# Input loaded first, modulation pairs regrouped over VectorE and TensorE, early splits of three late weights moved

### What does this kernel compute?

```python
c_act = jax.nn.silu(c)
mod = c_act @ w_ada[l] + b_ada[l]
shift1, scale1, gate1, shift2, scale2, gate2 = jnp.split(mod[:, None, :], N_MOD, axis=-1)
h = rmsnorm(x, norm1_w[l]) * (1.0 + scale1) + shift1
p = h @ w_in[l]
...
merged = (g_na * (o_na @ w_proj_na[l]) + g_gla * (o_gla @ w_proj_gla[l])
          + g_hg * (o_hg @ w_proj_hgrn[l]))
x = x + gate1 * (merged @ w_out[l])
h = rmsnorm(x, norm2_w[l]) * (1.0 + scale2) + shift2
ff = (jax.nn.silu(h @ w_ffn_gate[l]) * (h @ w_ffn_up[l])) @ w_ffn_down[l]
x = x + gate2 * ff
```

### What does the change do?

Input x is loaded ahead of every weight. Modulation matrices 0 and 1 come ahead of weight 0 and are reduced by VectorE before the norm is there; VectorE also makes the high part of weight 0. TensorE sums the pairs (2,3), (4,5) and (6,7), between the products that need only the high part of a chunk and those that need its low part. VectorE scales and splits the chunks two at a time. The later modulation matrices take other places in the stream and in VectorE's order. Pieces that need no split no longer hold up the loop of splits, and the splits of the first up pieces move: the low parts of the second and third are made at the first out piece.

```diff
--- before.py
+++ after.py
@@ -98,16 +98,16 @@
 
 
 NADA1, NADA = 8, 24
-ADA_PE = (0, 1, 3, 4, 6, 7)
-ADA_PAIR = {0: 0, 3: 1, 6: 2}
-STREAM = [("w", 0)] + [("ada", e) for e in range(NADA1)] + [("w", 1)] + [("ada", e) for e in range(8, 11)]
-STREAM += [("w", 2)] + [("ada", e) for e in range(11, 15)] + [("w", n) for n in (3, 4, 5, 6)] + [("ada", 15), ("w", 7), ("w", 8)]
-STREAM += [("ada", 16), ("ada", 17), ("w", 9), ("ada", 18), ("w", 10), ("ada", 19)] + [("w", n) for n in range(11, 16)]
+ADA_PE = (2, 3, 4, 5, 6, 7)
+ADA_PAIR = {2: 0, 4: 1, 6: 2}
+STREAM = [("ada", 0), ("ada", 1), ("w", 0)] + [("ada", e) for e in range(2, NADA1)] + [("w", 1)] + [("ada", e) for e in range(8, 11)]
+STREAM += [("w", 2)] + [("ada", e) for e in range(11, 14)] + [("w", n) for n in (3, 4, 5, 6)] + [("ada", 14), ("w", 7), ("w", 8), ("w", 9)]
+STREAM += [("ada", 15), ("ada", 16), ("w", 10), ("ada", 17), ("ada", 18), ("ada", 19)] + [("w", n) for n in range(11, 16)]
 STREAM += [("ada", 20), ("w", 16), ("ada", 21), ("w", 17), ("ada", 22), ("w", 18), ("w", 19), ("ada", 23)]
 STREAM += [("w", n) for n in range(20, NP)]
 
 
-ADA_OUT = {8: 1.1, 9: 1.2, 10: 1.3, 11: 1.4, 12: 1.5, 13: 1.6, 14: 1.7, 15: 6.9, 16: 7.2, 17: 7.3, 18: 8.9, 19: 9.9,
+ADA_OUT = {8: 1.1, 9: 1.2, 10: 1.3, 11: 1.4, 12: 1.5, 13: 1.6, 14: 6.9, 15: 7.5, 16: 8.8, 17: 8.9, 18: 9.4, 19: 9.7,
            20: 15.1, 21: 16.1, 22: 16.8, 23: 17.5}
 
 
@@ -137,11 +137,11 @@
 
         _ahead = {7: 2, 12: 2, 13: 3, 14: 3, 19: 2, 20: 3}.get(_e[1], 1) if _e[1] <= P_G[0] else 3
         if _e[1] in P_UP[1:4]:
-            _ahead = _e[1] - P_PR[3 + _e[1] - P_UP[0]] if _e[1] < P_UP[3] else _e[1] - P_OUT[0]
-        SPLIT_AT.append(max(_e[1] - _ahead, _from))
+            _ahead = _e[1] - (P_PR[-1] if _e[1] == P_UP[1] else P_OUT[0])
+        SPLIT_AT.append(0 if _e[1] in RAW_ONLY else max(_e[1] - _ahead, _from))
         _free.append((_e[1] + 1, _k))
     elif _e[1] < NADA1:
-        _free.append((_e[1] / NADA1, _k))
+        _free.append((_e[1] / NADA1 - (_e[1] < 2), _k))
     else:
         assert _from <= ADA_OUT[_e[1]]
         _free.append((ADA_OUT[_e[1]], _k))
@@ -166,7 +166,7 @@
 
 NTH_DVE = [sum(SLOT[("w", q)] == SLOT[("w", n)] and low_split(q) > 0 for q in range(n + 1)) for n in range(NP)]
 NTH_POOL = [sum(SLOT[("w", q)] == SLOT[("w", n)] and low_split(q) < COLS and q not in RAW_ONLY for q in range(n + 1)) for n in range(NP)]
-LOW_AT = [min(a + 1, n) for n, a in enumerate(SPLIT_AT)]
+LOW_AT = [P_OUT[0] if n in P_UP[1:3] else min(a + 1, n) for n, a in enumerate(SPLIT_AT)]
 
 
 PG_USES = (["rs"] + [f"st{c}" for c in range(6)] + ["base"] + [f"lv{l}" for l in range(NL)]
@@ -211,7 +211,7 @@
 def low_ahead(p):
 
     if p in P_OUT:
-        return 0
+        return P_UP[2] - P_OUT[0] if p == P_OUT[0] else 0
     return 3 if p in P_PR[:-1] else 0 if p == P_PR[-1] else 2 if p == P_NQ[0] or p >= NA_AT + NA_STEPS - 2 else 0
 
 
@@ -478,7 +478,7 @@
                     if name == "gates":
                         sp.wait_ge(unit_done, UNITS_TO[P_PR[-1]])
                         sp.wait_ge(mg_ready, 2)
-                if s == 1:
+                if s == 0:
                     for k in range(4):
                         sp.dma_start(XT[:, 2 * k:2 * k + 2, :], xt[:, 2 * k:2 * k + 2, :]).then_inc(x_bias_ld[k], 16)
                 if e == ("ada", NADA1):
@@ -787,6 +787,8 @@
                 pe.wait_ge(sum_read, ADA_PAIR[n] + 1)
                 if ADA_PAIR[n]:
                     pe.wait_ge(mod_read, ADA_PAIR[n])
+                else:
+                    pe.wait_ge(rstd1, 1)
                 for j in range(4):
                     last = pe.matmul(PM[:, j:j + 1], ROWS_IN[:, j * P:(j + 1) * P], PICK, start=True, stop=True)
                 last.then_inc(mod_done, 1)
@@ -824,17 +826,14 @@
                 pe.matmul(PM[:, h * HALF:(h + 1) * HALF], ONES, RSTD[:, h * HALF:(h + 1) * HALF], start=True, stop=True
                           ).then_inc(sq_used, 1)
             pe.wait_ge(c_ready, 1)
-            modulation_sums(0)
-            pe.wait_ge(rstd1, 1)
-            modulation_columns(0)
             weights(0)
             for k in range(KD):
+                first_products(k, False)
                 if k + 2 in ADA_PAIR:
                     modulation_sums(k + 2)
-                first_products(k, False)
+                first_products(k, True)
                 if k + 2 in ADA_PAIR:
                     modulation_columns(k + 2)
-                first_products(k, True)
             pe.wait_ge(mod_read, len(ADA_PAIR))
 
             for p in range(NP):
@@ -927,7 +926,6 @@
             own(act, F(CSIG[:, :], CB[:, :], ACT.Sigmoid), csig)
             act.wait_ge(param_in, 3)
             own(act, F(LB[:, 0, :], LB[:, 0, :], ACT.Exp), param_out)
-            high_part(0)
             own(act, F(SM[:, 46:47], EP[:, 1:2], ACT.Ln), csig)
 
             for k in range(KD):
@@ -955,12 +953,11 @@
                     act.wait_ge(mod_done, ADA_PAIR[n])
                 F(ROWS_IN[:, :], PG[:, 0:HALF], ACT.Copy).then_inc(sum_read, 1)
 
-            modulation_rows(0)
             for k in range(KD):
                 act.wait_ge(xs_ready, k + 1)
                 F(HS[:, k, :], XT[:, k, :], ACT.Identity, bias=MOD[:, k:k + 1]).then_inc(h_hi, 1)
-                if k + 2 in ADA_PAIR:
-                    modulation_rows(k + 2)
+                if k + 1 in ADA_PAIR:
+                    modulation_rows(k + 1)
                 if k == 5:
                     high_part(1)
 
@@ -1219,7 +1216,7 @@
                     act.wait_ge(h2_ready, KD)
                     act.sem_inc(pm_free, 1)
                     preload(ACT.Silu)
-                if p in [P_NQ[0]] + P_OUT[:-1]:
+                if p in P_NQ + P_OUT[:-1]:
                     continue
                 while high < NP and SPLIT_AT[high] <= p:
                     high_part(high)
@@ -1267,13 +1264,11 @@
 
             def modulation(e):
 
-                if e in ADA_PAIR:
+                if e:
                     dve.wait_ge(mod_done, ADA_PAIR[e] + 1)
                     two = lambda ap, at: ap[:, at:at + 16].rearrange("p (h e) -> p e h", e=8)[:, e:e + 2, :]
                     own(dve, tt(two(MOD, 0), PM[:, 0:4].rearrange("p (e h) -> p e h", h=2), two(PRM, PC_BADA), ALU.add), mod_read)
-                n = 2 if e in ADA_PAIR else 1
-                if e not in ADA_PE or e in ADA_PAIR:
-                    step(stt(SCL[:, 0, e:e + n], MOD[:, 8 + e:8 + e + n], 1.0, PRM[:, PC_N1 + e:PC_N1 + e + n], ALU.add, ALU.mult))
+                step(stt(SCL[:, 0, e:e + 2], MOD[:, 8 + e:10 + e], 1.0, PRM[:, PC_N1 + e:PC_N1 + e + 2], ALU.add, ALU.mult))
 
 
             lb, lg = LB[:, 0, :], PRM[:, PC_LB:PC_LB + 8]
@@ -1291,23 +1286,27 @@
                 o = OM[:, :, v]
                 step(ts(o, o, CK[:, CK_MB + v:CK_MB + v + 1], None, ALU.mult))
                 step(stt(o, LB[:, 1, 0:4], CK[:, CK_MA + v:CK_MA + v + 1], o, ALU.mult, ALU.add))
+            ada_rows(0)
+            ada_rows(1)
+            dve.wait_ge(raw_ld[slot_of(0)], 16 * NTH_LOAD[("w", 0)])
+            dve.tensor_copy(high_cols(0, 0, COLS), RAW[slot_of(0)][:, :]).then_inc(hi_done, 1)
             low_part(dve, 0)
+            modulation(0)
             dve.wait_ge(rstd1, 3)
 
             def scaled_chunk(k):
 
-                if k not in ADA_PE:
-                    ada_rows(k)
-                modulation(k)
+                if k in ADA_PAIR:
+                    modulation(k)
                 own(dve, stt(XT[:, k, :], XT[:, k, :], SCL[:, 0, k:k + 1], RSTD[:, :], ALU.mult, ALU.mult), xs_ready)
 
-            scaled_chunk(0)
-            for k in range(KD):
-                if k + 1 < KD:
-                    scaled_chunk(k + 1)
-                dve.wait_ge(h_hi, k + 1)
-                own(dve, stt(HS[:, KD + k, :], XT[:, k, :], MOD[:, k:k + 1], HS[:, k, :].bitcast(F32), ALU.add, ALU.subtract), h_lo)
-                if k == 6:
+            for k in range(0, KD, 2):
+                scaled_chunk(k)
+                scaled_chunk(k + 1)
+                for j in (k, k + 1):
+                    dve.wait_ge(h_hi, j + 1)
+                    own(dve, stt(HS[:, KD + j, :], XT[:, j, :], MOD[:, j:j + 1], HS[:, j, :].bitcast(F32), ALU.add, ALU.subtract), h_lo)
+                if k == 4:
                     low_part(dve, 1)
             dve.wait_ge(cst_ld, 16)
             step(dve.tensor_copy(MASK[:, :, :], CSTG[:, CC_LEV:CC_LEV + NL * P].rearrange("p (l t) -> p l t", t=P)))
@@ -1527,13 +1526,12 @@
                     for e in range(8, 14):
                         ada_rows(e)
                     low_part(dve, P_F[0])
-                    ada_rows(14)
                 if p == P_GK0:
                     low_part(dve, P_GV0)
-                    ada_rows(16)
-                    ada_rows(17)
+                    ada_rows(15)
                 if p == P_GK1:
                     low_part(dve, P_GV1)
+                    ada_rows(18)
                     ada_rows(19)
                 if p == P_NV[1]:
```

(5 more changed lines are left out.)

### What does the profiler show before the change?

How to read it: one execution, slowest core, us unless ns; L and a number is a source line. 1 busy time by engine, 2 the same in 40 slices (tenths; PEclk the granted TensorE clock), 3 DMA queues, 4 the chain that set the end, 5 groups by cost and what they waited for, 6 DMA issues and landing times.

```text
span 607.9 us, 9519 instructions; the slowest of 8 cores (595.5 to 607.9 us)
## 1 busy us (share of the span) xinstructions
PE 558.3 (92%) x3780; PEld 490.2 (81%) x3780; DVE 403.8 (66%) x614; ACT 320.6 (53%) x414; POOL 12.4 (2%) x11
## 2 busy tenths in 40 slices
PE   3869798999999979999999999899989969999995
PEld 1248797888877778899999999688988859999884
DVE  4067766477666655487677954655779348888894
ACT  5543343333325363664734336667896167878871
POOL 0000000000000000002021100000000000000000
PEclk9979898999999989999999999899999997999998
DMA  8966885302120713307233049998589997999900
GB/s 251 331 186 187 263 275 210 138 10 71 35 70 10 256 47 139 139 1 222 88 116 139 9 140 291 344 325 314 170 323 293 342 333 273 327 341 333 360 22 35
DMA packets 21940, 117.90 MB, mean 194 GB/s; under 512 B 2168, under 2 KB 6664, under 8 KB 9096
## 3 DMA queue, kind: packets, MB, share of 16 engines
q1 hardware_dynamic: 21896, 117.30, 57.3%
HBM read 116.76 MB, written 0.53 MB: 193 GB/s over the span
## 4 chain that ended last, share of the span: by engine, by line
PE 71%; DVE 9%; DMA 9%; ACT 6%; issue 4%; SPq 1%; DVEq 0%; ACTq 0%
PE BANK L587 47%; DMA RAW<-in_stream 5%; PE PG L688 5%; DMA XT<-in_xt 3%; DVE RAW L1264 3%; PE PM L699 3%; DVE LO L537 2%; ACT HI L920 2%; PE PG L712 2%; PE BANK L610 2%; PE PG L733 2%; PE PG L760 2%; PE PG L734 2%; PE BANK L644 1%; PE PV L769 1%
## 5 line engine op out<-in xcount | busy, mean ns | idle before, releaser
L537 DVE TENSOR_TENSOR LO<-RAW,HI 128x2048 fp32r<-128x2048 f32 (+1 forms) x73 | 164.3, 2262 | 31.4 <-ACT HI L920 24.4
L587 PE MATMUL BANK<-HI,HS 128*128 128x256 f32 x880 | 165.2, 289 | 7.8 <-ACTq L996 4.3
L920 ACT ACTIVATE HI<-RAW 128x2048 fp32r<-128x2048 f32 (+1 forms) x73 | 137.9, 1895 | 32.0 <-DMA RAW<-in_stream 22.6
L587 PEld LDWEIGHTS BANK<-HI,HS 128*128 128x128 f32 x880 | 139.4, 195 | 10.4 <-ACTq L996 4.7
L587 PE MATMUL BANK<-LO,HS 128*128 128x256 f32 x440 | 125.6, 285 | 0.0
L587 PE MATMUL BANK<-HS,HI 128*128 128x512 f32 (+1 forms) x384 | 111.7, 369 | 2.4 <-DVE LO L537 2.4
L587 PEld LDWEIGHTS BANK<-LO,HS 128*128 128x128 f32 x440 | 85.7, 195 | 0.0
L587 PEld LDWEIGHTS BANK<-HS,HI 128*128 128x128 f32 x384 | 70.3, 190 | 13.0 <-DVE LO L537 2.6
L587 PE MATMUL BANK<-HS,LO 128*128 128x512 f32 (+1 forms) x192 | 70.1, 365 | 0.0
L587 PE MATMUL BANK<-HI,H2H 128*128 128x256 f32 x168 | 49.6, 295 | 4.6 <-DVE LO L537 4.6
L1264 DVE CUSTOM_DVE_ANT_0 RAW<-RAW,CB 128x1024 f32<-128x1024 f32 x36 | 44.1, 1225 | 12.6 <-DMA RAW<-in_stream 11.5
(11 more groups left out here) (269 smaller groups left out, 828.3 us busy)
## 6 DMA issues: line engine op xcount, KB each, us to landing
RAW<-in_stream SPq DMA_DIRECT2D x100, 1024.0 KB, 8.0
XT<-in_xt SPq DMA_DIRECT2D x4, 1024.0 KB, 15.8
BIAS<-in_bias SPq DMA_DIRECT2D x8, 320.0 KB, 9.6
RAW<-in_stream SPq DMA_DIRECT2D x2, 512.0 KB, 5.4
G<-gate_rows SPq DMA_DIRECT2D x2, 512.0 KB, 11.4
CSTG<-in_cst SPq DMA_DIRECT2D x1, 640.0 KB, 9.6
CB<-in_c SPq DMA_DIRECT2D x1, 512.0 KB, 3.8
XO<-in_xo SPq DMA_DIRECT2D x1, 512.0 KB, 10.6
```

The source lines that it names most:

```text
L537: ins = engine.tensor_tensor(part(LO, k, *c), part(RAW, k, *c), high_cols(p, *c).bitcast(F32), ALU.subtract)
L587: last = pe.matmul(to, l, r, start=(k == 0 and m == 0), stop=(k == n - 1 and m == 2))
L920: F(high_cols(p, 0, width), part(RAW, k, 0, width), ACT.Copy).then_inc(hi_done, 1)
```

### How long did it take before?

| what | value |
|---|---|
| time, median of 3 | 609.95 us (609.2 to 612.56) |
| the profiled execution's time | 609.68 us |
| span of its slowest core (7) | 607.9 us |
| spans of the eight cores | 595.5 to 607.9 us |
| TensorE matmul busy | 558.3 us, 92% |
| VectorE busy | 403.8 us, 66% |
| ScalarE busy | 320.6 us, 53% |
| moved by DMA | 117.90 MB, mean 194 GB/s |

### What happened to the run time?

The changed kernel takes 607.02 us (median of 7 executions, 603.28 to 661.48), beside 609.77 us (609.15 to 612.56) for the kernel before in the same series. The profiled execution took 604.75 us, its slowest core (5) 603.0 us.

What follows compares the result with a forecast made beforehand. TensorE's chain of 128x256 products was taken to hold the bulk of the time, untouched by the change. Gains of 8 + 2 + 4 = 14 us, less 2 for returning waits, gave 598 us, range 590 to 605.

Steps and rivals of the forecast that it cites:

- the start: From the landing of x to the last low chunk: that chunk at 65 to 66 us instead of 73.05, 7 to 8 us.
- the decay-log stretch: From 210 to 230 us, TensorE idle 4.3 of 20: one modulation matrix and one load less, 2 us gained.
- the up pieces: Ahead of the second up piece, TensorE's waits for a high and a low split, 1.92 and 2.30 us, go: 4 us.
- nothing on VectorE stands between the pairs of chunks: After the first scaled chunk VectorE's way is clear and ring slots free earlier; weight 1 lands near 57, not 65.
- The way to the other side: Three pairs in a four-slot ring chain sums to loads, splits delay the residual, late matrices stall decay logs: 614 us.
- slower: The outcome that the changed kernel takes longer than the kernel before, given a chance of 0.05.
- The 2 us taken off for waits that come back later: Deduction of 2 us from the 14 us sum of the three gains, for waits that return later in the kernel.

### Why was the prediction right or wrong?

The forecast was 598 us (590 to 605) from three gains, 8 us at the start, 2 in the decay-log stretch and 4 ahead of the second up piece, less 2. Measured were 607.02 us and, by the ratio, a gain of 4.7 us. The direction was right, the size was not.

**The main cause of the measured gain is the moved splits at the up pieces, and the start, which was to bring most of it, brings nothing.** With the splits moved alone the kernel took 0.9919 of the time before (4.9 us less), as much as the whole change; with everything but them it took 1.0057 (3.5 us more). The two do not add up to the measured 4.7 us, so what the rest of the change costs lies, by these ratios, between nothing and those 3.5 us.

- **The start, forecast at 8 us, is the step that failed.** The load order did what was said: x is there and normed 3.5 us earlier (medians 34.0 and 30.5), and the first chunk is scaled 3.1 us earlier, more than the 1 to 2 forecast: the high copy and the subtraction of weight 0 took VectorE 3.5 us (1.23 and 2.29) where 4.5 had been put. But by the third chunk the lead was gone (scaled at 44.4, before at 43.4). What failed is the claim that nothing on VectorE stands between the pairs of chunks, and with it the last low chunk at 65 to 66 us. It came at 70.4, beside 71.2 before; weight piece 1, forecast to land near 57, landed at 59.1 (63.3 before), and piece 2 was ready 2.6 us later than before. Two causes were shown on the chip. First, the high and low split of weight piece 1 (1.81 and 2.29 us in the chain) stood ahead of the seventh chunk's scaling; with them behind the chunks that scaling came at 62.8 and not 65.1, and piece 2 at 99.0 and not 102.8. Second, in TensorE's program the change puts each pair's sums behind the high products of a chunk, and TensorE reached them only when those were done. The pair (2,3) had landed at 35.6 and its sums began at 39.5, behind 16 products at 0.21 us each, the lower of the two clock levels; the sums of all three pairs, 2.4, 1.9 and 1.9 us, stand in the chain of waits ahead of the scaling that needs them. With the sums ahead of those products the seventh chunk was scaled at 61.1, the load of matrix 5 went out 5.2 us earlier, piece 2 was ready at 97.3 and the ratio was 0.9848.
- **The way to the other side came true in its outcome and not in its chain.** It said that the three pairs in a four-slot ring chain the sums to loads of 7 to 8 us, and that the start then gains nothing. The start gained nothing, but no sum waited for a load: on all eight cores both matrices of each pair had landed before TensorE reached their sums, for the second pair at 47.3 and 49.0 us in the median. The 9.0 us between the loads of matrices 5 and 7 (41.2 and 50.2) went, from one pair's sums to the next, through the low products, the columns of the modulation, the scaling on VectorE, the high part on ScalarE and 16 more products. An outcome in which the start gains nothing should have had more weight than the 0.05 given to slower.
- **How the start lost more than its gain.** The seventh chunk was scaled at 65.1 and not 61.4, so TensorE had been idle for 2.81 us when its products came, on every core. The 16 products behind that wait took 3.4 us; with piece 1's splits behind the chunks there was no wait and they took 2.0. So piece 0 ended later although its last chunk was ready earlier, and the load that waits for its slot went out at 75.3 and not 73.2. This load, that of piece 2 and that of matrix 11 then went out within 2.2 us, where they had been spread over 5.1. Matrix 11 took 12.3 us and not 7.3. VectorE takes the matrices in order, so it waited, and so did piece 2. With the three spread over 6.4 us, by moving piece 1's splits, matrix 11 took 7.2 again. That bunching is the reason for the long landing fits all the kernels run; it was not isolated. TensorE's longer wait at piece 2 also cost clock: from 100 to 130 us the granted clock was 0.89 and not 0.94 on the same core, and the step from piece 2 to piece 3 took 13.6 us and not 11.6.
- **The decay-log stretch, forecast at 2 us, was right in size.** From piece 8 to piece 16 the change gains 2.4 us, 3.1 by piece 9, of which some is given back: VectorE reduces matrices 16 to 18 later, and TensorE is idle 3.6 us between 240 and 350 us where it was idle 0.6. With the up pieces' splits put back the stretch still gained 1.2 us, and in the two kernels in which piece 8 did not come later than before by more than 0.5 us (piece 1's splits behind the chunks, sums first) 1.8 and 1.5. The splits moved alone, which touch nothing there, show 0.7, so medians of one profile differ by that much. The late matrices were not tried by themselves, so the share of their new order is argued, and that the size agrees may be chance.
- **The up pieces, forecast at 4 us, gained more.** The two splits and the small steps between were 4.6 us. This is the term that was too small: it left out the clock. On the slowest core of before TensorE, after two idle stretches of 2.7 and 4.6 us, ran the next 48 products in 8.48 us (0.177 each, with 0.64 granted from 503 to 511 us); without the second gap they took 5.47 us (0.114). Against that the low clock already fell on the transposes and the first up piece (7.13 us and not 5.54). By this pair of traces 4.6 + 3.0 - 1.6 = 6.0 us are gained. Over the eight cores the stretch from the transposes (the 16 matmuls ahead of the first up piece) to the end of those 48 products takes 18.4 us before and 12.4 after; six of the eight cores of the changed kernel show the low clock on its first part, two of before. Between VectorE's splits of piece 41 and of piece 49 the medians gain 7.4, but the later of these runs ahead of TensorE; the end gains 4.7. The Trainium skill, "TensorE: Matmul & The Clock Gate", "Part 1: The HAM clock gate", says that the array's clock is gated by how busy it has been, between two levels, 1.2 and 2.4 GHz. The trace agrees: the same matmul takes 0.21 us at the one and 0.12 at the other.
- **The 2 us taken off for waits that come back later** should have been the larger term. What came back at the start alone was the whole 3.1 us by which the first chunk came earlier and 4.5 us more, by piece 8.

### What carries over to other kernels?

An earlier input is worth only what the next link of the chain lets through: loading it 3.5 us earlier brought nothing by itself here. When a ring of a few slots feeds an engine that works through its program in order, write the cycle down (slot free, load, landing, use, slot free) and ask at each use whether it waits for its load or for its place in the engine's order. Here the loads had landed by then, and moving the use ahead of the products queued before it brought some 4.6 us. Look in the same way at each long instruction of other work (here two splits) placed between two links of a chain. A wait ahead of TensorE costs its length and often clock behind it, so a gap closed can return more than the gap, as long as another just before it has not already lowered the clock. Two parts of a change need not add up to the whole: the splits measured 4.9 us alone, and the rest cost 3.5 us without them and nothing clear with them.

### What did the runs show of the hardware?

Three loads of 1 MB follow each other (matrix 10, piece 2, matrix 11). In the medians of the six kernels the third took longest to land where they went out closest together:

```
issued within   2.2    2.3    3.8    5.1    5.1    6.4 us
third lands in 12.3   11.6    9.1    7.3    8.1    7.2 us
```

Nothing else was held fixed between these kernels, so this is a pattern and not a rule. Issuing earlier delivered later here: matrix 11 went out 0.8 us earlier than before and landed 3.5 us later, as the loads ahead of it had moved towards it.

A wait of TensorE shows in the speed of what follows: behind an idle stretch of 2.81 us the next 16 products took 3.4 us on the median core of the changed kernel, and behind one of 0.9 us, or none, the same products took 2.0.

One profile can mislead on a small difference. With the splits put back, the median core of the profile ended at 603.8 us, as before (603.7); over its ten executions it ended at 606.2, beside 603.2. The eight cores of that profile ended up to 13.6 us apart (597.2 and 610.8 us), and the time is that of the slowest.
